# Placing u from PSUM, the last tables of E in other banks, and the first transposes of x one group sooner

## What was changed

The scaled u is written back to the PSUM bank in which it stands (`z`), and the 16 copies of each half read it there (`zq`); `us` is gone. The transposes of the imaginary table use banks 6, 7, 3 and 5 in place of 6, 7, 2 and 3. ScalarE's copy of the third of these tables and its square of `rsb` stand behind its 8 copies of u, and the square reads `rsb` in SBUF; VectorE's copy of the fourth stands behind its 8 copies. `drive(h)` waits for three (h = 0) or four (h = 1) of the tables' copies on each engine in place of four, and for `rsb` alone. Units 2 and 3 of `w_in` wait for the copies of u, whose source bank they overwrite. In the last down product of FFN 1, the transposes of x of tile 0 come after groups 4 and 5 of three matmuls in place of 5 and 6.

```diff
@@ -89,7 +89,7 @@
 ACC = (2, 3, 4, 5)
 SIDE_BANKS = (0, 1, 6, 7)
 GLU_BANKS = (6, 7, 0, 1)
-E_BANKS = (6, 7, 2, 3)
+E_BANKS = ((6, 7, 2, 3), (6, 7, 3, 5))
 EA = (0, 2)
 STAT = (256, 0)
 TURNED = (2, 3, 7)
@@ -107,6 +107,7 @@
             return ctx.enter_context(nc.semaphore(name))
 
 
+        ps = ctx.enter_context(nc.psum_tensor("ps", [P, 8, 512], F32))
         raw = sb("raw", [P, SLOTS, UNIT])
         wH = sb("wH", [P, SLOTS, UNIT], F32R)
         wL = sb("wL", [P, SLOTS, UNIT], F32R)
@@ -141,8 +142,7 @@
         u4 = bufB[:, :].rearrange("p (b c) -> p b c", b=NB)
         bufA = sb("bufA", [P, 2048])
         pp = bufA[:, :].rearrange("p (t n) -> p t n", t=NT)
-        us = bufA[:, 0:1024].rearrange("p (i n) -> p i n", i=NCH)
-        usq = us.rearrange("p i (c s) -> p i c s", s=T)
+        zq = ps[:, 0:2, :].rearrange("p h (i c s) -> p h i c s", i=2, s=T)
         diag = bufA[:, 1024:1280].rearrange("p (t n) -> p t n", t=NT)
         rsb2 = tg[:, 0, 0:SEQ]
         sqy = bufA[:, 0:1024].rearrange("p (i n) -> p i n", i=NCH)
@@ -181,7 +181,6 @@
         bbi = regT[:, 2304:2560].rearrange("p (b h) -> p b h", b=NB)
         pa = regT[:, 2560:3072].rearrange("p (b h) -> p b h", b=NB)
         pb = regT[:, 3072:3584].rearrange("p (b h) -> p b h", b=NB)
-        ps = ctx.enter_context(nc.psum_tensor("ps", [P, 8, 512], F32))
 
         kcf = kc[:].rearrange("p b c -> p (b c)")
         u4q = bufB[:, :].rearrange("p (i q c) -> p i q c", i=NCH, q=4)
@@ -487,10 +486,7 @@
                     nc.scalar.activation(diag[:, t, :], ident[:], ACT.Copy, scale=rs[:, t:t + 1]).then_inc(diag_done, 1)
                 act.wait_ge(rsb_ps, l + 1)
                 nc.scalar.activation(rsb[:], ps[:, 4, 0:SEQ], ACT.Copy).then_inc(rsb_done, 1)
-                act.wait_ge(ul_done, l * 16 + 8)
-                nc.scalar.activation(rsb2, ps[:, 4, 0:SEQ], ACT.Square).then_inc(rsb_done, 1)
                 E_turned(l, 1, 0)
-                E_turned(l, 1, 2)
 
             def E_turned(l, r, b):
 
@@ -498,7 +494,7 @@
                     act.wait_ge(ssm_ready, l * 2 + 2)
                 act.wait_ge(et_ps, l * 8 + (4 * r + b + 1))
                 nc.scalar.activation((ETr, ETi)[r][:, 4 * b:4 * b + 4, :],
-                                     ps[:, E_BANKS[b], :].rearrange("p (b c) -> p b c", b=4),
+                                     ps[:, E_BANKS[r][b], :].rearrange("p (b c) -> p b c", b=4),
                                      ACT.Copy).then_inc(et_done, 1)
 
             def silus(l, f, i, unit_b, between=None):
@@ -606,7 +602,7 @@
                     act.wait_ge(us_done, l * 2 + (h + 1))
                     for n in range(UA):
                         s, q = n % 4, n // 4
-                        nc.scalar.activation(u4q[32 * s:32 * s + 32, 2 * h:2 * h + 2, q, :], usq[32 * q:32 * q + 32, 2 * h:2 * h + 2, :, s],
+                        nc.scalar.activation(u4q[32 * s:32 * s + 32, 2 * h:2 * h + 2, q, :], zq[32 * q:32 * q + 32, h, :, :, s],
                                              ACT.Copy).then_inc(u4a_done, 1)
 
                 def place_taps(k):
@@ -644,6 +640,10 @@
                     nc.scalar.activation(dst, zgT[:, 2 * h:2 * h + 2, :], ACT.Copy).then_inc(zgh_done, 1)
 
                 drive_in(0)
+                E_turned(l, 1, 2)
+                act.wait_ge(ul_done, l * 16 + 8)
+                act.wait_ge(rsb_done, l * 2 + 1)
+                nc.scalar.activation(rsb2, rsb[:], ACT.Square).then_inc(rsb_done, 1)
                 split_at(l, U_IN + 3)
                 act.wait_ge(kc_full, l + 1)
                 place_taps(0)
@@ -848,7 +848,7 @@
                     dve.wait_ge(ssm_ready, l * 2 + 2)
                 dve.wait_ge(et_ps, l * 8 + (4 * r + b + 1))
                 nc.vector.tensor_copy((ETr, ETi)[r][:, 4 * b:4 * b + 4, :],
-                                      ps[:, E_BANKS[b], :].rearrange("p (b c) -> p b c", b=4)).then_inc(etd_done, 1)
+                                      ps[:, E_BANKS[r][b], :].rearrange("p (b c) -> p b c", b=4)).then_inc(etd_done, 1)
 
             def hidden(l, f, i, between=None):
 
@@ -908,8 +908,8 @@
 
                 dve.wait_ge(wt_used, used(l, U_IN + h))
                 dve.wait_ge(rsb_done, l * 2 + 1)
-                nc.vector.tensor_tensor(us[:, 2 * h:2 * h + 2, :], ps[:, h, :].rearrange("p (i n) -> p i n", i=2),
-                                        two(rsb[:]), ALU.mult).then_inc(us_done, 1)
+                z = ps[:, h, :].rearrange("p (i n) -> p i n", i=2)
+                nc.vector.tensor_tensor(z, z, two(rsb[:]), ALU.mult).then_inc(us_done, 1)
 
             def c_evac(l, h):
 
@@ -924,7 +924,7 @@
                 for n in range(UA, 16):
                     s, q = n % 4, n // 4
                     nc.vector.tensor_copy(u4q[32 * s:32 * s + 32, 2 * h:2 * h + 2, q, :],
-                                          usq[32 * q:32 * q + 32, 2 * h:2 * h + 2, :, s]).then_inc(u4d_done, 1)
+                                          zq[32 * q:32 * q + 32, h, :, :, s]).then_inc(u4d_done, 1)
 
             def v_evac(l, h):
 
@@ -1032,8 +1032,8 @@
 
                 scaled_u(l, 0)
                 E_turned(l, 1, 1)
+                drive_in(l, 0)
                 E_turned(l, 1, 3)
-                drive_in(l, 0)
                 split_at(l, U_IN + 3)
                 rotate_in(l, 0)
                 scaled_u(l, 1)
@@ -1541,7 +1541,7 @@
 
             def turn_tile0(l, m):
 
-                q0 = 4 if m == 2 else 5
+                q0 = 4 if m in (1, 2) else 5
                 return {q0: lambda: turn_x(l, m, 0), q0 + 1: lambda: turn_x(l, m, 1)}
 
             def down(l, f, i, n, slot, first=False, **more):
@@ -1647,7 +1647,8 @@
                 n = U_IN + j
                 take(l, n)
                 if j in (2, 3):
-                    pe.wait_ge(us_done, l * 2 + (j - 1))
+                    pe.wait_ge(u4a_done, l * (2 * UA) + UA * (j - 1))
+                    pe.wait_ge(u4d_done, l * (2 * (16 - UA)) + (16 - UA) * (j - 1))
                 elif j in (4, 6):
                     pe.wait_ge(c_out, l * 2 + (j // 2 - 1))
                 elif j in (5, 7):
@@ -1669,14 +1670,16 @@
 
             def turn_E(l, r, b):
 
-                if r == 1 and b in EA:
-                    pe.wait_ge(et_done, l * 4 + (b // 2 + 1))
+                if r == 1 and b == 0:
+                    pe.wait_ge(et_done, l * 4 + 1)
+                elif r == 1 and b < 3:
+                    pe.wait_ge(etd_done, l * 4 + b)
                 elif r == 1:
-                    pe.wait_ge(etd_done, l * 4 + (b // 2 + 1))
+                    pe.wait_ge(tg_done, l * 16 + 8)
                 elif b == 2:
                     pe.wait_ge(tg_done, l * 16 + 6)
                 for j in range(4):
-                    last = nc.tensor.transpose(ps[:, E_BANKS[b], j * P:(j + 1) * P],
+                    last = nc.tensor.transpose(ps[:, E_BANKS[r][b], j * P:(j + 1) * P],
                                                (Er, Ei)[r][:, 4 * b + j, :, :].rearrange("p s c -> p (s c)"), ident[:])
                 last.then_inc(et_ps, 1)
 
@@ -1701,9 +1704,9 @@
 
                     pe.wait_ge(u4a_done, l * (2 * UA) + UA * (h + 1))
                     pe.wait_ge(u4d_done, l * (2 * (16 - UA)) + (16 - UA) * (h + 1))
-                    pe.wait_ge(rsb_done, l * 2 + 2)
-                    pe.wait_ge(et_done, l * 4 + 4)
-                    pe.wait_ge(etd_done, l * 4 + 4)
+                    pe.wait_ge(rsb_done, l * 2 + 1)
+                    pe.wait_ge(et_done, l * 4 + (3 + h))
+                    pe.wait_ge(etd_done, l * 4 + (3 + h))
                     for b in range(8 * h, 8 * h + 8):
                         c = slice(NCK * (b % 8), NCK * (b % 8) + NCK)
                         mul(ps[:, 2 + h, c], ETr[:, b, :], u4[:, b, :], start=True, stop=True)
```

## The computation

```python
for i in range(DEPTH):
    h = h + 0.5 * swiglu(rmsnorm(h, ffn1_norm[i]), ...)         # D_FF = 2816
    z = rmsnorm(h, mix_norm[i]) @ w_in[i]                       # 2048 columns: b, c, v, s
    y_a = z_b * (conv3(z_c * z_v) + conv_b)                     # 512 channels
    # S5 on u = z_s (512 channels, 32 groups of 16, complex state of 64 per group)
    bu = einsum("blgh,gph->blgp", u, bb)                        # real and imaginary
    s = associative_scan(s[l] = a * s[l-1] + bu[l])
    y_s = GLU(gelu(Re(C s) + D * u))
    h = h + concat[rmsnorm(y_a), rmsnorm(y_s)] @ w_out[i]
    h = h + 0.5 * swiglu(rmsnorm(h, ffn2_norm[i]), ...)
    h = h + (p[i] @ ple_w_proj[i]) * sigmoid(rmsnorm(h, ple_norm[i]) @ ple_w_gate[i])
return rmsnorm(h, final_norm)
```

## Where the time went without the edit

| what | value |
|---|---|
| time, median of 3 runs | 1028.62 us (1028.34 to 1031.51) |
| the profiled execution: its time, its span | 1028.92 us, 1027.1 us |
| TensorE (PE) busy | 1009.9 us, 98% |
| VectorE (DVE) busy | 657.4 us, 64% |
| ScalarE (ACT) busy | 512.3 us, 50% |
| granted TensorE clock, mean | 0.998 |
| share of the chain that ended last: PE / ACT / DVE | 96% / 1% / 1% |
| on that chain, one matmul of 512 columns in the last down product | 0.23 us |
| on that chain, four transposes of x | 0.44 us |
| DVE busy in 230 to 260 us, of each 10 us | 9.89, 9.86, 9.86 us |
| PE's waits between 205 and 230 us, and between 230 and 290 us | 0.8 us, none |

### Profiler output for the unedited kernel

One profiled execution on the slowest core, in us unless ns is written; L12 is line 12 of the kernel. 1 busy time (PEld: TensorE's weight loads), 2 busy tenths in 40 slices (PEclk: granted clock), 3 DMA queues, 4 the chain that ended last, 5 costly groups with the idle time before them and its releaser, 6 DMA issues.

```text
span 1027.1 us, 15146 instructions
## 1 busy us (share of the span) xinstructions
PE 1009.9 (98%) x5377; PEld 856.8 (83%) x5377; DVE 657.4 (64%) x760; ACT 512.3 (50%) x702; POOL 368.8 (36%) x579
## 2 busy tenths in 40 slices
PE   7999999999999999999999999999999999999996
PEld 6888888899988888888878888888998888888885
DVE  5545666689876546665777545547898664545565
ACT  5544444474754434444555444445746454444454
POOL 6888999610137889950009600001002000000001
PEclk9999999999999999999999999999999999999999
DMA  8855555433547755554636555653334665555531
GB/s 277 252 178 196 175 192 196 132 124 105 183 164 195 257 170 198 169 200 164 205 123 208 202 190 178 202 181 116 114 124 165 199 210 177 190 191 177 204 143 42
DMA packets 143419, 181.57 MB, mean 177 GB/s; under 512 B 18384, under 2 KB 125584, under 8 KB 143376
## 3 DMA queue, kind: packets, MB, share of 16 engines
q1 hardware_dynamic: 143088, 180.48, 53.2%
q10 hardware_dynamic: 288, 0.52, 0.1%
HBM read 179.93 MB, written 1.05 MB: 176 GB/s over the span
## 4 chain that ended last, share of the span: by engine, by line
PE 96%; ACT 1%; DVE 1%; DMA 1%; issue 1%; POOL 0%; SPq 0%; POOLq 0%; ACTq 0%; DVEq 0%
PE ps L1442 30%; PE ps L1444 29%; PE ps L1443 29%; PE ps L1563 2%; PE ps L1457 1%; PE ps L1726 1%; PE ps L1709 1%; PE ps L1710 1%; PE ps L1679 1%; ACT bufB L609 1%; DMA raw<-in_ffn_w_up_dram 1%; DVE wL L781 0%; ACT wH L426 0%; DVE xres L822 0%; DVE tg L799 0%
## 5 line engine op out<-in xcount | busy, mean ns | idle before, releaser
L781 DVE TENSOR_TENSOR wL<-raw,wH 128x1024 fp32r<-128x1024 f32 x336 | 426.1, 1310 | 131.0 <-ACT wH L426 131.0
L426 ACT ACTIVATE wH<-raw 128x1024 fp32r<-128x1024 f32 x336 | 336.3, 1052 | 134.1 <-PE ps L1444 127.5
L1442 PE MATMUL ps<-wH,uH 128*128 128x512 f32 x832 | 329.9, 396 | 4.1 <-DVE wL L781 2.9
L1444 PE MATMUL ps<-wH,uL 128*128 128x512 f32 x832 | 324.5, 390 | 0.0
L1443 PE MATMUL ps<-wL,uH 128*128 128x512 f32 x832 | 324.1, 390 | 0.0
L1442 PEld LDWEIGHTS ps<-wH,uH 128*128 128x128 f32 x832 | 156.3, 188 | 37.1 <-DVE uL L808 2.9
L1444 PEld LDWEIGHTS ps<-wH,uL 128*128 128x128 f32 x832 | 156.2, 188 | 33.4
L1443 PEld LDWEIGHTS ps<-wL,uH 128*128 128x128 f32 x832 | 156.5, 188 | 30.5
L1442 PE MATMUL ps<-wH,hTH 128*128 128x512 f32 x352 | 138.0, 392 | 0.0
L1444 PE MATMUL ps<-wH,hTL 128*128 128x512 f32 x352 | 137.4, 390 | 0.0
L1443 PE MATMUL ps<-wL,hTH 128*128 128x512 f32 x352 | 137.0, 389 | 0.0
(11 more groups left out here) (187 smaller groups left out, 1092.3 us busy)
## 6 DMA issues: line engine op xcount, KB each, us to landing
raw<-in_ffn_w_down_dram SPq DMA_DIRECT2D x88, 512.0 KB, 3.9
raw<-in_ffn_w_gate_dram SPq DMA_DIRECT2D x86, 512.0 KB, 4.0
raw<-in_ffn_w_up_dram SPq DMA_DIRECT2D x86, 512.0 KB, 5.0
raw<-in_w_in_dram SPq DMA_DIRECT2D x32, 512.0 KB, 4.1
raw<-in_w_out_dram SPq DMA_DIRECT2D x16, 512.0 KB, 3.7
raw<-in_ple_w_gate_dram SPq DMA_DIRECT2D x16, 512.0 KB, 3.7
raw<-in_glu_w_dram SPq DMA_DIRECT2D x4, 512.0 KB, 3.8
raw<-in_ple_w_proj_dram SPq DMA_DIRECT2D x4, 512.0 KB, 3.8
```

The source lines that it names most:

```text
L426: nc.scalar.activation(wH[:, slot, w], raw[:, slot, w], ACT.Copy).then_inc(wh_done, 1)
L781: nc.vector.tensor_tensor(wL[:, slot, w], raw[:, slot, w], wH[:, slot, w].bitcast(F32), ALU.subtract).then_inc((wl_half, wl_done)[a], 1)
L1442: mul(o, sH, vH, start=start, stop=False)
L1444: return mul(o, sL, vH, start=False, stop=stop)
```

## Timing with the edit

About level: a run takes 0.31% less time than it did.

The kernel takes 1026.55 us as the median of 9 runs (1026.27 to 1027.22), against 1028.62 us before (1028.34 to 1031.66, 9 runs): 2.07 us less. The ratio is 0.9969, with a 95% interval of 0.9957 to 0.998. The ratio is taken over all runs.

A forecast was written before the change was run, and what follows sets the result against it. The prediction took TensorE to bound the kernel, on the last-ending chain for 96% of the span. 0.6 + 0.55 = 1.15 us per layer, 2.3 us in two layers, gave 1026.4 us, range 1024.9 to 1028.6 us.

The forecast's parts named there:

- 0.6 us at the drive product: Ahead of drive(0): ScalarE's eight copies of u, still 3.56 us, begin and end 0.6 us sooner per layer; 0.2 us of wait stays.
- 0.55 us at the transposes: Hand-over from the down product: transposes of tile 0 jump one matmul group of about 0.68 us, winning 0.55 us per layer.
- The cap: At drive(0): if PSUM reads are quicker, the gain is at most TensorE's idle time of 0.84 us.
- The wait behind: TensorE's wait for VectorE's second residual: the residual comes up to 0.68 us sooner, winning 0.4 us.
- The wait between the halves: TensorE's split wait between the two halves, after the transposes: up to 0.2 us won.
- Its other side: Strided PSUM copies of u cost 0.6 instead of 0.43 us each, placings end over 1 us later, drive(1) waits: 1030 us.
- The delay of 0.4 us for ScalarE's next weight split: The moved table copy delays ScalarE's next weight split by about 0.4 us, off the path, as TensorE needs it much later.
- The full VectorE from 230 us on: VectorE is almost full from 230 to 260 us, so a little of the gain may be lost there.

## Looking back

### Why the prediction was right in its time and wrong in its parts

The forecast was 1026.4 us, a gain of 2.3 us, made of 0.6 us at the drive product and 0.55 us at the transposes of x in each of two layers. The kernel took 1026.55 us, against 1028.62 us before. That the total came out is luck: the gain at the drive product was put 0.36 us per layer too low, and the one at the transposes, which was a small loss, 0.61 us too high.

**The main cause.** In each layer TensorE waited, ahead of the first drive product, for the copies that place the scaled u. In the kernel after, ScalarE's eight copies read PSUM and take 2.31 us in place of 3.56 us, a copy of a table on each engine comes behind them, and this wait is gone. From the first matmul of unit 1 to the drive product it was 217.99 - 214.04 = 3.95 us and is now 217.25 - 214.26 = 2.99 us. Layer 1 shows the same, 722.33 - 718.38 = 3.95 us and 720.61 - 717.62 = 2.99 us. That is 0.96 us per layer and 1.92 us in all, nearly the whole of what was measured.

**The step "0.6 us at the drive product, 0.84 at most" was mis-sized.** It took the eight ScalarE copies at the price of before, 3.56 us, and let only their start move. For that alone it was right: with the tables' copies moved but u in SBUF, the drive product came 0.57 us sooner and 0.27 us of the wait stayed. But such a copy of 32 x 128 elements, every fourth of a row, costs ScalarE 267 ns out of PSUM and 426 ns out of SBUF, so eight took 2.31 us. The cap was too low as well. The 0.84 us of idle time are counted from the modelled end of TensorE's last matmul, 0.28 us after its start, while in this stretch the next matmul starts 0.12 us after the one before. So the idle time understates what can be won, 0.96 us between starts.

**Neither half of this part removes the wait alone.** With u scaled and read in PSUM but the tables' copies still ahead, the kernel took 1027.65 us; with the tables' copies behind the placing but u in SBUF, 1027.62 us; the kernel before, measured beside them, took 1028.46 us. The drive product starts when the last of three is done, TensorE's first half of unit 1, ScalarE's copies and VectorE's. TensorE's last matmul of that half starts 2.83 us after its first in both kernels, so with the cadence of 0.12 us TensorE is free at 2.95 us. In layer 0, counted in us from the first matmul of unit 1 and worked out from the timelines:

| kernel | ScalarE's last copy | VectorE's last copy | drive product |
|---|---|---|---|
| before | 3.90 | 3.37 | 3.95 |
| u in PSUM, order as before | 2.62 | 3.54 | 3.64 |
| u in SBUF, tables' copies behind | 3.33 | 2.71 | 3.38 |
| both (after) | 2.06 | 2.89 | 2.99 |

Reading PSUM shortens ScalarE's part and leaves VectorE as the last; the other order moves both engines but leaves ScalarE at its SBUF price. Only with both does the placing end about when TensorE arrives. The two gains alone, 0.31 and 0.57 us per layer, already add up to 0.88 of the 0.96 us, so each works nearly apart from the other.

**The step "0.55 us at the transposes" failed.** It said that the transposes of x, one group sooner, bring the second residual up to 0.68 us sooner (it came 0.38 us sooner, 4.56 us after the first in place of 4.94), and that this wins 0.4 us of TensorE's wait for it and up to 0.2 us of a wait between its halves, 0.55 us in all. With this edit alone the kernel took 1028.57 us against 1028.46 us (ratio 1.0006, interval 0.9993 to 1.0019), and unit 0 of `w_in` starts 9.21 us after the first residual in place of 9.15.

- A stall in front was put at nothing. TensorE comes to the first transposes before the first half of the residual is written: the previous matmul begins at 197.37 us, the transposes at 197.86 us, 0.49 us apart where the cadence is 0.23, so about 0.26 us are lost. The prediction's own numbers held a part of it: it had the half ready near 197.6 us and the transposes at 198.12 us, which one group of 0.68 us sooner is 197.44 us. After the stall, the four transposes and the matmul behind them also begin 0.41 us apart in place of 0.35, which makes 0.32 us lost in front.
- The wait behind was smaller than 0.4 us. From the last group of tap matmuls to the transposes of tile 1 it was 0.59 us before (202.03 to 202.62 us) and is 0.34 us after (202.51 to 202.85 us), where nothing is waited for. So 0.25 us are won there, less than is lost in front, and these transposes begin 5.74 us after the first residual in place of 5.67.
- The wait between the halves, 0.18 us, was worth nothing. Unit 0 also needs the low half of u, whose chain over VectorE and ScalarE starts from the transposes of tile 1. It ended 0.10 us ahead of unit 0 before and after, and from the first of these transposes to unit 0 it was 3.48 us before and 3.47 us after.

The run that left the first block where it was and moved only the second one group ahead had no stall in front: its transposes of tile 1 begin 5.39 us after the residual, and unit 0 8.87 us after it, 0.28 us sooner than before. The stall in front is thus what turned this gain into a loss. The change with only this block moved, and the placing from PSUM as it is, was not run; by these distances it would take another 0.34 us per layer off, an estimate.

**What the prediction feared did not come.** Its other side had the PSUM copies at 0.6 us each; they cost 0.27 us on ScalarE and 0.29 us on VectorE (0.27 before), with both engines in one bank. The delay of 0.4 us for ScalarE's next weight split turned into a gain, because the eight copies gave back 1.25 us and the two moved instructions stand for 0.83 us (216.32 to 217.15 us). The full VectorE from 230 us on took nothing in the kernel after. In the run with u in SBUF and the tables behind, about 0.15 us per layer went at a block of the GLU product that needs a result of VectorE, so this part of the worry was real; why the kernel after loses nothing there is not shown.

The balance is 0.96 us won and 0.06 us lost per layer, 1.80 us in all. By the two traces it is 1.86 us: the spans differ by 1027.1 - 1025.4 = 1.7 us, and the profiled execution of after had come to layer 0's place of the change 0.16 us later. The rest to 2.07 us is within what runs differ by: two runs of the kernel after are up to 0.95 us apart.

### What to carry to other kernels

When an operation waits for copies on two engines, write down when each one ends and when the consumer arrives, and change until the last of the three is the consumer; speeding up one engine alone can hand the wait to the other. For small copies choose the memory by the engine's own rows, with the step of the source as it will be: here, at a step of 16 bytes, ScalarE was far quicker out of PSUM and VectorE slightly quicker out of SBUF. Before moving a step one group ahead, check its input to the tenth of a microsecond: if that is not ready, the stall in front can eat what is won behind, and moving only the second step can be worth more than moving both. And read what a wait is worth from the distances between starts, and from the chain that the next step really hangs on.

### What the runs showed of the hardware

The copies of u read every fourth element of a row, a step of 16 bytes, 128 elements on each of 32 partitions. With this step ScalarE is 159 ns quicker out of PSUM. The rows of the two groups of copies over the whole span, before (line 609, from SBUF) and, in the second fence, after (line 605, from PSUM); the numbers are minimum, median and maximum in ns:

```profile
L609 ACT ACTIVATE bufB<-bufA x32: 416/426/438, 214.4 to 733.6; 32x128 f32<-32x128 f32 x32
```

```profile
L605 ACT ACTIVATE bufB<-ps x32: 265/267/270, 214.0 to 730.8; 32x128 f32<-32x128 f32 x32
```

Without a step the memory matters little. The square of `rsb` is the same operation on 256 elements in both kernels, from PSUM before (line 491) and from SBUF after (line 646), 380 and 409 ns in layer 0:

```profile
L491 ACT ACTIVATE tg<-ps 128x256 f32<-128x256 f32 x1 | 0.4, 380 | 0.0
```

```profile
L646 ACT ACTIVATE tg<-ctmp 128x256 f32<-128x256 f32 x1 | 0.4, 409 | 0.0
L453 ACT ACTIVATE uH<-tg 128x512 fp32r<-128x512 f32 x1 | 0.6, 632 | 0.0
```

Out of PSUM the step cost nothing: 128 elements without it took 278 ns (line 533 of the kernel after, run once), with it 267 ns. Out of SBUF the only other instructions on 128 elements also multiply by a factor per partition (405 ns). An estimate from 409 ns for 256 and 632 ns for 512 elements (line 453) is 409 - 223 / 2 = 298 ns, so of the 426 ns some 130 ns go to the step. No run changed the step alone, so this share of the step is an estimate.

VectorE goes the other way, and by little. The same copies on it, before (first fence, from SBUF) and after (second fence, from PSUM):

```profile
L926 DVE COPY bufB<-bufA x32: 261/270/274, 215.0 to 732.5; 32x128 f32<-32x128 f32 x32
```

```profile
L926 DVE COPY bufB<-ps x32: 284/291/298, 214.6 to 731.0; 32x128 f32<-32x128 f32 x32
```

The Trainium skill, "Perfetto Trace Analysis", section "Optimizing Scalar/DVE Operations", gives the data-access overhead of one instruction as about 93 ns for ScalarE on SBUF and 51 ns on PSUM, and about 60 and 125 ns for VectorE, and says that profiled latencies are about twice this. The trace agrees in direction on both engines. In size, ScalarE's difference was 409 - 380 = 29 ns without a step, where the page's figures give 42 to 84 ns as an estimate, and 426 - 267 = 159 ns at the 16-byte step; VectorE's was 291 - 270 = 21 ns at the 16-byte step, where they give 65 to 130 ns. The measured values decide.

Scaling u in place, with the source and the destination in the same PSUM bank, cost VectorE 696 ns in place of 688 ns into SBUF (medians of 4).
